# Ten input-projection pairs per layer as seven block products each, with weight sums on GpSimd

### What is the reference?

```python
h = modulate(rms_norm_2(x, norm1_g), shift1, scale1)   # 256 x 1024
p = h @ w_in                                           # 1024 -> 5376 columns
p_ret, p_rwkv, p_conv = slices of p                    # 2048, 1792, 1536 columns
q, k, v, g = jnp.split(p_ret, 4, axis=-1)
y_ret  = retention(q, k, v, g, positions, ret_gn_g)    # rotary on q and k, chunks of 128
y_rwkv = rwkv7_time_mix(p_rwkv, ...)                   # mixing, low-rank products, recurrence
y_conv = short_conv(p_conv, conv_w)
gates  = jax.nn.sigmoid(h @ w_gate + b_gate)           # 1024 -> 3072 columns
merged = sum(gates_i * (y_i @ w_branch[i]))
x = x + gate1 * (merged @ w_o)
x = x + gate2 * hier_moe(modulate(rms_norm_2(x, norm2_g), shift2, scale2), ...)  # 32 experts, 2 per token
```

### Which lines change?

Pairs 11 to 20 of each layer's input projection are computed as one level of Strassen's scheme (Winograd's form). The 1024 input channels are split in two, the 256 columns in two and the 256 tokens in two, and seven products of half size in each dimension take the place of eight: 28 products of 128 columns for a pair in place of 16 of 256 columns. GpSimd computes four sums of `hT` once a layer and, for each such pair, four sums of weight blocks (128x512 elements each) into two sets of buffers. The pair needs a second bank for a corner that is read three times by ScalarE, and VectorE joins the corners with three additions. The sine and cosine tables of the rotary embedding are computed earlier; the single wait for the two activations ahead of the low-rank products is split in two; one copy for the second layer's first pair and two semaphores are moved or merged; three idle products, which do no work, are added per layer around the routing of the experts (3 become 4, and 2 new ones behind).

```diff
+SEVEN = tuple(range(11, 21))
...
 def pair_after(l, p):
-    n = (PAIRS - 1) * l + p - 2
+    n = USE_AT[l, p]
     return n % BANKS, n // BANKS + 1
...
+                def seven_products(p, h, o, n):
+                    g = seven_at(l, p)
+                    s1, s2, s4 = WS[g % 2]
+                    t1, t2, t3, t4 = HSUM
+                    z, y1, w, y = regions(o)
+                    m = n + 1
+                    x = acc[m % BANKS][:, 0:P]
...
+                    def product(dst, lhs, rhs, first=False):
+                        for k in range(4):
+                            ins = mul(dst, lhs[:, k, :], rhs[:, k, :], first and k == 0, False, skip_group_check=True)
+                        return ins
...
+                    if h == 0:
+                        if m >= BANKS:
+                            pe.wait_ge(dense_read[m % BANKS], m // BANKS)
+                        product(x, w_block(p, 0, 0), h_block(0, 0), True).then_inc(sems["corner_full"], 1)
+                        product(z, w_block(p, 1, 0), h_block(1, 0), True)
+                        pe.wait_ge(sems["sums_ready"], sums_at(l, p) + 1)
+                        product(y, s1, t1)
+                        pe.wait_ge(sems["sums_ready"], sums_at(l, p) + 2)
+                        pe.wait_ge(sems["corner_read"], 2 * g + 1)
+                        product(x, s2, t2).then_inc(sems["corner_full"], 1)
+                    else:
+                        product(w, w_block(p, 1, 1), t4)
+                        pe.wait_ge(sems["sums_ready"], sums_at(l, p) + 3)
+                        product(y1, s4, h_block(1, 1)).then_inc(dense_full[n % BANKS], 1)
+                        pe.wait_ge(sems["sums_ready"], sums_at(l, p) + 4)
+                        pe.wait_ge(sems["corner_read"], 2 * g + 2)
+                        product(x, w_block(p, 0, 1), t3).then_inc(dense_full[m % BANKS], 1)
...
                 pe.wait_ge(sems["small_loaded"], L.nxt("small_loaded", 48))
-                pe.wait_ge(sems["lora_in"], L.nxt("lora_in", 2))
                 n0 = BANK_AT[f"lora{l}"]
                 for g in range(3):
+                    if g != 1:
+                        pe.wait_ge(sems["lora_in"], L.nxt("lora_in"))
...
-                idle_products(acc[pair_after(l, OVER_PAIR)[0]], 3)
+                idle_products(acc[pair_after(l, OVER_PAIR)[0]], 4)
...
+                idle_products(acc[pair_after(l, OVER_PAIR)[0]], 2)
...
+                def joined(p):
+                    b, full = pair_after(l, p)
+                    m, copied = sum_after(l, p)
+                    o, c = acc[b], CORNERS[seven_at(l, p) % 2]
+                    f0, f1 = (PR[:, in_tiles(p), :][:, h, :] for h in range(2))
+                    dve.wait_ge(dense_full[b], full)
+                    dve.wait_ge(dense_read[m], copied)
+                    v.tensor_tensor(f0, c[:, 0:2 * P], o[:, 0:2 * P], ALU.add)
+                    step(v.tensor_tensor(two(f1), bcast(c[:, 2 * P:3 * P], 2), two(o[:, 2 * P:4 * P]), ALU.add))
+                    v.tensor_tensor(f0[:, P:2 * P], f0[:, P:2 * P], o[:, 3 * P:4 * P], ALU.add).then_inc(dense_read[b], 1)
...
                     step(v.tensor_tensor(x, x, part(PART), ALU.add))
+                    if j >= 2 and j % 2 == 0:
+                        joined(10 + j // 2)
                     if 5 <= j < 9:
...
+                def corners_out(p):
+                    g = seven_at(l, p)
+                    if p in SEVEN[2:]:
+                        b, full = pair_after(l, SEVEN[SEVEN.index(p) - 2])
+                        act.wait_ge(dense_read[b], full)
+                    m, full = sum_after(l, p)
+                    x, c = acc[m][:, 0:P], CORNERS[g % 2]
+                    act.wait_ge(sems["corner_full"], 2 * g + 1)
+                    f(c[:, 0:P], x, ACT.Copy).then_inc(sems["corner_read"], 1)
+                    act.wait_ge(sems["corner_full"], 2 * g + 2)
+                    f(c[:, P:2 * P], x, ACT.Copy).then_inc(sems["corner_read"], 1)
+                    act.wait_ge(dense_full[m], full)
+                    f(c[:, 2 * P:3 * P], x, ACT.Copy).then_inc(dense_read[m], 1)
...
+            def column_sums(l, p):
...
+                if n >= 2:
+                    b, full = pair_after(*((l, SEVEN[SEVEN.index(p) - 2]) if p in SEVEN[2:] else (l - 1, SEVEN[SEVEN.index(p) - 2])))
+                    pool.wait_ge(dense_full[b], full)
+                s1, s2, s4 = WS[n % 2]
+                a11, a12, a21, a22 = w_block(p, 0, 0), w_block(p, 1, 0), w_block(p, 0, 1), w_block(p, 1, 1)
+                g.tensor_tensor(s1, a21, a22, ALU.add).then_inc(sems["sums_ready"], 1)
+                pool.wait_ge(sems["sums_ready"], sums_at(l, p) + 1)
+                g.tensor_tensor(s2, s1, a11, ALU.subtract).then_inc(sems["sums_ready"], 1)
+                pool.wait_ge(sems["sums_ready"], sums_at(l, p) + 2)
+                g.tensor_tensor(s4, a12, s2, ALU.subtract).then_inc(sems["sums_ready"], 1)
+                pool.wait_ge(sems["sums_ready"], sums_at(l, p) + 3)
+                g.tensor_tensor(a21, a11, a21, ALU.subtract).then_inc(sems["sums_ready"], 1)
+                pool.wait_ge(sems["sums_ready"], sums_at(l, p) + 4)
...
                 pool.wait_ge(sems["rw_ops"], l + 1)
                 nc.gpsimd.memset(S1[0:64, 256:512], 0.0)
                 nc.gpsimd.memset(S1[64:128, 0:256], 0.0).then_inc(sems["cleared"], 1)
+                pool.wait_ge(sems["cleared"], l + 4)
+                for p in SEVEN:
+                    column_sums(l, p)
```

More of the change, by code:

```diff
@@ L236, in nxt, with seven_at, sums_at @@
         return self.seen[name]
+def seven_at(l, p):
+    return len(SEVEN) * l + SEVEN.index(p)
+def sums_at(l, p=None):
+    return 4 * (len(SEVEN) + 1) * l + (0 if p is None else 4 * (SEVEN.index(p) + 1))
+USE_AT, _n = {}, 0
+for _l in range(DEPTH):
+    for _p in range((2, 1)[_l], PAIRS):
+        USE_AT[_l, _p] = _n
+        _n += 1 + (_p in SEVEN)
 def filled(n, i=0):
@@ L256, in pair_after, with sum_after @@
 def pair_after(l, p):
-    n = (PAIRS - 1) * l + p - 2
+    n = USE_AT[l, p]
+    return n % BANKS, n // BANKS + 1
+def sum_after(l, p):
+    n = USE_AT[l, p] + 1
     return n % BANKS, n // BANKS + 1
@@ L294, in build @@
         sm = sb("sm", [P, 512])
+        hsum3 = sb("hsum3", [P, 512])
         CW, W2, W3, ASG = 256, 320, 384, 448
@@ L336, in build @@
             "ff_full", "ff_read", "ff_act", "asum_ready", "down_done", "combined", "down_turned", "kr_rope", "kr_spread", "q_roped",
-            "c_sig", "c_silu", "ada_loaded0", "ada_loaded1", "ada_summed", "mod_done", "rot_in", "rot_tables", "swapped",
+            "c_sig", "ada_loaded0", "ada_loaded1", "ada_summed", "mod_done", "rot_in", "rot_tables", "swapped",
             "ahead_in", "g_sig", "ret_kq", "ret_norm", "head_var", "head_std",
             "mixed", "lora_in", "decay_sum", "decay_exp", "kk_sq", "kk_sqrt", "rw_bonus", "rw_ops",
-            "v_mixed", "row_ready", "x_new", "rw_norm", "y_conv", "cleared", "branch_done", "merged",
+            "v_mixed", "row_ready", "x_new", "rw_norm", "y_conv", "cleared", "branch_done", "merged", "sums_ready", "corner_full", "corner_read",
             "router_max", "perm_ready", "sq_summed", "route_rstd", "router_exp", "router_w", "moe_sig",
@@ L354, in build @@
         spill = [{n: ctx.enter_context(nc.semaphore(f"{n}_{l}")) for n in
-                  ("spill_stored", "spill_cw", "spill_slot0", "spill_slot1", "spill_slot2", "spill_full", "spill_read", "spill_turned", "spill_x", "spill_sig", "spill_gated",
+                  ("spill_stored", "spill_slot0", "spill_slot1", "spill_slot2", "spill_full", "spill_read", "spill_turned", "spill_x", "spill_sig", "spill_gated",
                    "spill_h", "spill_down")} for l in range(DEPTH)]
@@ L451, in sel, with h_block, w_block, regions @@
             return t[:, g % 2, tt * P:(tt + 1) * P]
+        k4 = lambda ap: ap.rearrange("p (k n) -> p k n", k=4)
+        HSUM = [k4(flat(GT[:, 10:12, :])), k4(flat(GT[:, 22:24, :])), k4(hsum3[:, :]), k4(flat(POOL_CD[:, 78:80, :]))]
+        WS = [[k4(flat(YB[:, 6 * b + 2 * r:6 * b + 2 * r + 2, :])) for r in range(3)] for b in range(2)]
+        CORNERS = [small_w[:, 640:1024], flat(stat[:, :, :])[:, 0:384]]
+        def h_block(kb, t):
+            return hT[:, 4 * kb:4 * kb + 4, t * P:(t + 1) * P]
+        def w_block(p, kb, h):
+            W = ring[2 + p // 2 % 2][:, 0:(SLOT if p < 20 else 2048)].rearrange("p (k n) -> p k n", k=KT)
+            c = (2 * (p % 2) + h) * P
+            return W[:, 4 * kb:4 * kb + 4, c:c + P]
+        def regions(o):
+            return (o[:, j * P:(j + 1) * P] for j in range(4))
         DIAG = small_w[:, :].rearrange("p (k n) -> p k n", k=KT)
@@ L608, in weights @@
                     else:
-                        b, full = pair_after(l, LAST_PAIR[q - 2])
+                        p = LAST_PAIR[q - 2]
+                        b, full = sum_after(l, p) if p in SEVEN else pair_after(l, p)
                         sp.wait_ge(dense_full[b], full)
```

(56 more changed lines are left out.)

### What did one profiled run look like?

The page is one execution under the profiler, slowest core; times in us unless marked ns, Lnnn a source line. Parts: engine busy times, 40 slices in busy tenths (PEclk is TensorE's granted clock), DMA queues, the critical chain, the costliest instruction groups (busy, mean ns, idle before and its releaser), DMA issues.

```text
span 2394.3 us, 29418 instructions
## 1 busy us (share of the span) xinstructions
PE 2260.5 (94%) x12866; PEld 1507.3 (63%) x12866; DVE 673.2 (28%) x1225; ACT 400.3 (17%) x787; POOL 392.0 (16%) x347
## 2 busy tenths in 40 slices
PE   9999999999999999999988888899999999888878
PEld 8776676676668888888333333378888863333324
DVE  5532224423215733423100000044443221000001
ACT  4320113621013320211000000033112020000001
POOL 2387631258752000000000000000000000000000
PEclk9999999999999999999999999999999999999999
DMA  7377731358752332349999999953232799999998
GB/s 275 116 310 284 303 137 66 127 220 343 302 191 80 109 141 89 106 163 401 420 428 428 427 428 427 415 193 132 100 111 103 282 396 427 428 427 428 428 426 318
DMA packets 136844, 654.67 MB, mean 273 GB/s; under 512 B 9864, under 2 KB 15112, under 8 KB 108168
## 3 DMA queue, kind: packets, MB, share of 16 engines
q1 hardware_dynamic: 136712, 652.72, 68.1%
HBM read 651.64 MB, written 1.05 MB: 273 GB/s over the span
## 4 chain that ended last, share of the span: by engine, by line
PE 73%; DMA 21%; DVE 3%; ACT 1%; SPq 1%; issue 1%; POOL 0%; DVEq 0%; ACTq 0%
PE bank L744 72%; DMA ring<-in_w_exp_up 9%; DMA PRGT<-in_w_exp_up 5%; DMA PRGT<-in_w_exp_down 4%; DMA PRGT<-in_w_exp_gate 3%; SPq L658 1%; ACT R L3210 1%; PE bank L1339 0%; DVE sm L2083 0%; POOL PRGT L3308 0%; DVE PRGT L2409 0%; DMA R<-in_x 0%; ACT SQ L3250 0%; PE bank L930 0%; DVE PRGT L2077 0%
## 5 line engine op out<-in xcount | busy, mean ns | idle before, releaser
L744 PE MATMUL bank<-hT,ring 128*128 128x256 f32 x3296 | 733.8, 380 | 0.0
L744 PEld LDWEIGHTS bank<-hT,ring 128*128 128x128 f32 x3296 | 619.8, 190 | 100.2 <-issue 15.3
L744 PE MATMUL bank<-PRGT,R 128*32 128x512 f32 x1120 | 274.9, 608 | 30.6 <-DMA PRGT<-in_w_exp_up 20.1
L744 PE MATMUL bank<-ring,R 128*32 128x512 f32 (+1 forms) x992 | 248.4, 584 | 33.2 <-DMA ring<-in_w_exp_up 18.2
L3386 POOL TENSOR_TENSOR SQ<-xT 128x512 f32<-128x512 f32 x4 | 4.2, 1056 | 1470.6 <-DVE xT L2801 1470.3
L744 PE MATMUL bank<-PRGT,SQ 128*32 128x512 f32 (+2 forms) x864 | 193.9, 530 | 17.3 <-ACT SQ L3250 12.2
L744 PE MATMUL bank<-PRGT,ring 128*128 128x256 f32 (+5 forms) x1136 | 197.0, 373 | 0.6 <-ACT PRGT L3007 0.6
L744 PEld LDWEIGHTS bank<-PRGT,R 128*32 128x32 f32 x1120 | 74.5, 112 | 195.4 <-issue 194.9
L744 PEld LDWEIGHTS bank<-PRGT,ring 128*128 128x128 f32 (+3 forms) x1136 | 163.2, 172 | 31.6 <-issue 3.1
L744 PE MATMUL bank<-ring,SQ 128*32 128x512 f32 (+2 forms) x640 | 167.1, 519 | 8.3 <-ACT SQ L3250 8.3
L744 PEld LDWEIGHTS bank<-ring,R 128*32 128x32 f32 (+1 forms) x992 | 68.4, 114 | 159.4 <-issue 159.1
(11 more groups left out here) (400 smaller groups left out, 2148.6 us busy)
## 6 DMA issues: line engine op xcount, KB each, us to landing
PRGT<-in_w_exp_gate SPq DMA_DIRECT2D x42, 2048.0 KB, 31.9
ring<-in_w_exp_up SPq DMA_DIRECT2D x36, 2048.0 KB, 31.9
ring<-in_mlp_w SPq DMA_DIRECT2D x32, 2048.0 KB, 8.7
PRGT<-in_w_exp_down SPq DMA_DIRECT2D x30, 2048.0 KB, 31.3
PRGT<-in_w_exp_up SPq DMA_DIRECT2D x28, 2048.0 KB, 31.9
PRGT<-in_w_ada SPq DMA_DIRECT2D x32, 1536.0 KB, 11.7
ring<-in_w_exp_down SPq DMA_DIRECT2D x24, 2048.0 KB, 33.5
ring<-in_w_exp_gate SPq DMA_DIRECT2D x22, 2048.0 KB, 32.3
```

Of the source, the lines that this page charges most:

```text
L744: return mm(o, lhsT=lhsT, rhs=rhs, start=first, stop=last, **kw)
```

### What were the times without the change?

| what | value |
|---|---|
| time, median of 3 (lowest to highest) | 2396.29 us (2395.72 to 2397.76) |
| the profiled execution's own time | 2396.13 us |
| its span | 2394.3 us |
| PE busy | 2260.5 us, 94% |
| DVE busy | 673.2 us, 28% |
| ACT busy | 400.3 us, 17% |
| POOL busy | 392.0 us, 16% |
| granted TensorE clock, mean | 0.991 |
| HBM traffic | 654.67 MB, mean 273 GB/s |

### What was predicted before the run?

TensorE was taken as the bound, 94% busy. Of 13.4 us saved over twenty pairs about 4 stay, plus 1.22 us and part of 0.7 from waits: 2391 us, range 2384 to 2400.

### What happened to the run time?

Run time went up by 0.83%.

The changed kernel takes 2417.14 us (median of 6 runs, 2415.06 to 2417.77) against 2396.82 us before (2395.72 to 2397.76, 6 runs): a ratio of 1.0083, 95% interval 1.0073 to 1.0094.

The account below looks back on a forecast made before the run.

Parts of the forecast that it names:

- GpSimd needs four sums a pair ... so it keeps ahead: Strassen pairs: four GpSimd sums at 1.27 us each take 5.1 us, less than TensorE's 6.2 us and up.
- to set the pace of those steps already: Rotary steps before the change: VectorE's row ends at 877.01 us and TensorE's weight load starts at 877.07.
- strongest way to a slower kernel: VectorE slows GpSimd to 1.8 us a sum, 7.2 a pair; TensorE waits in most pairs; end near 2403 us.
- The block products of a pair: TensorE, each Strassen pair: 28 products of 128 columns take 6.23 us against 6.90, saving 0.67 us with every release free.
- The collision in the rotary steps: Long first half collides with three joining additions, about 1.2 us; four steps take about 17 us against 14.7, losing 3.6 a layer.
- The stall at the fourth swap: In the chain of small steps, the swap waits for a join and holds the next corner copy back: 0.9 us lost.
- the forecast's own terms (6.7 less 3.6, 0.9 and 0.5): Per layer: 6.7 us gained, less 3.6 in rotary steps, 0.9 at the fourth swap, 0.5 for scattered releases; about 2 stay.
- The small parts: Splitting the activation wait and moving tables out saves 1.22 us idle ahead of layer 0's low-rank products, part of a later 0.7.
- The later wait of 0.71 us: Idle time after layer 0's low-rank products; part of its 0.7 us should be saved by the split wait and moved tables.

Follow-up runs that it names:

- the small parts alone: Kernel before with only earlier rotary tables, the split activation wait, layer 1's copy moved and three more idle products per layer, no Strassen or sums: 2393.72 us against 2396.70.

### Why was the prediction wrong?

**The main cause.** GpSimd's sums slow VectorE, and TensorE waits for VectorE in these stretches. With the sums cut to one column and everything else of the change in place, the kernel took 2386.65 us in place of 2417.14; with the sums put into the kernel before, and no block products, it took 2431.69 in place of 2395.74. So in the changed kernel the sums cost about 30 us, and the rest of the change gains 9. An operation of VectorE on two SBUF tensors of 512 columns took 1.64 us beside a sum and 0.69 us without one. The Trainium skill's page "SBUF — State Buffer", section "Who interferes with whom", states this rule: a VectorE instruction with two SBUF inputs contends with a GpSimd instruction that reads SBUF, one in a two-port mode, which tensor_scalar can enter, contends with GpSimd too, and "it's an exclusive lock". The traces agree with it: a join that reads one operand from PSUM took 287 ns with sums and 288 without, and a tensor_scalar row of 192 columns took 1318 ns in place of 320.

**The step that failed** was "GpSimd needs four sums a pair ... so it keeps ahead". It is true as it stands: each of the four sums has a median of 1.27 to 1.28 us, the longest took 2.13, and the list of what TensorE's products waited for has no weight sum. But it priced only GpSimd's own pace. What the sums do to VectorE was put at nothing, without a reason, and it cost the 30 us. Most of the sums fell on the chains of small steps, where TensorE needs a row from VectorE for each step. The prediction added VectorE's own work there: it put the four rotary steps, in which VectorE also turns the queries and keys, at about 17 us, from 14.7. With the sums they took 24.8. It also took VectorE to set the pace of those steps already. VectorE was only just in time: the rotary steps took 14.73 us in the kernel before, and the first four of the chain, without rotary work, 862.57 - 847.86 = 14.71. The prediction's strongest way to a slower kernel had the contention turned round: VectorE was to slow GpSimd to 1.8 us a sum, with an end near 2403 us. In the rotary steps GpSimd lost 0.1 to 0.3 us a sum, VectorE 0.9 to 1.1 us an operation.

**The clock** was no term at all. Before, TensorE hardly stood still in the dense stage: from 780 to 900 us it was busy for at least 39.29 of each 40 us. In the changed kernel waits of 3.45, 4.86 and 4.14 us are each followed by products at a granted clock of 0.50 (9.02 us for 4.70 at the low-rank products), and idle products in six waits gave 9.1 us back. Not every such wait pulls the clock down: in the kernel before with the sums alone, a wait of 3.49 us in layer 0's rotary steps left the clock at 1.00 over the next 4.8 us, and one of 3.37 us in the same steps was followed by 0.69 over 5.2 us. And in the changed kernel a wait of only 2.36 us was followed by 0.57 over 3.5 us. The Trainium skill's page "TensorE: Matmul & The Clock Gate", section "What's actually happening", states that a clock gate passes 2.4 GHz to a busy array and 1.2 GHz to an idle one. Here the granted clock was 0.50 over the 9 us behind the wait of 3.45 us, 0.89 in two 40 us windows, and 1.00 in the same windows with idle products in the waits.

**What held.** The block products of a pair: 6.23 us were forecast (28 products of 128 columns); where nothing waits, a first half takes 920.47 - 916.89 = 3.58 and a second 914.76 - 912.08 = 2.68 us, 6.26 together, against 6.90. The collision in the rotary steps, the four small steps in which VectorE also turns the queries and keys: without the sums they took 16.1 us, forecast 17, before 14.7. The stall at the fourth swap, where ScalarE waits for a join and the next corner copy comes late: 0.60 us in each layer, forecast 0.9; in layer 0 it is 0.60 without the sums too. The block products' net gain without the sums is about 6 us (9.1 less the 3.0 of the small parts alone), forecast 4; the forecast's own terms (6.7 less 3.6, 0.9 and 0.5) add up to 1.7 us a layer, 3.4 in all.

**The small parts** were forecast to save 1.2 us and part of 0.7; alone they gave 3.0 (interval 0.5 to 4.8, from the ratio 0.9980 to 0.9998 of 2396.7). In their trace 1.24 us came ahead of the low-rank products, as forecast. The later wait of 0.71 us did not shrink, so that step missed, and what was gained behind layer 1's steps (1.4 us in the trace) was not foreseen. In the change the split of the wait and the moved tables could not help: the idle time that they were to remove grew from 1.22 to 3.45 us, because the four sums of `hT` ran just then and VectorE's two scalar_tensor_tensor operations took 2.20 us in place of 0.87. With those four sums moved to a later place the change took 2412.17 us.

**What stays open.** The kernel before with the sums alone lost 36 us in its timed runs and 31 in its trace; the other 5 are not explained. The runs that were not profiled had a lower mean clock, so the clock may be the cause, but no trace shows it. Why a wait of 3.49 us left the clock alone and shorter ones did not is open too. The transposes behind the 4.86 us wait of layer 0 and the steps were not tried with the weight sums moved elsewhere, so whether any place for them keeps the 9 us is not shown.

### What carries over to other kernels?

Work given to an idle GpSimd is not free when VectorE is on the path that sets the pace: list VectorE's operations in that stretch, mark those that read only SBUF, and add to each of them what is left of a running GpSimd operation. The additions with one operand in PSUM stood beside GpSimd's work here at no cost (287 ns against 288). And a wait of TensorE of 2.4 to 4.9 us can cost more than itself, since in all but one of the waits told of here the products behind it ran at a lower clock; idle products in the wait show how much of it is the clock.

### What was not expected of the hardware?

The size of a VectorE operation hardly matters beside GpSimd. In layer 0 of the kernel after, the timeline has the same two operations twice, first with no sum and then beside sums:

```profile
823.63 0.16 DVE L2437 TENSOR_SCALAR SQ<-PRGT 128x4 f32<-128x4 f32 x1
823.83 1.67 DVE L2439 SCALAR_TENSOR_TENSOR PRGT<-SQ,vec,PRGT 128x256 f32<-128x256 f32 x4
...
834.00 1.61 POOL L3523 TENSOR_TENSOR PRGT<-ring 128x512 f32<-128x512 f32 x1
834.41 1.23 DVE L2437 TENSOR_SCALAR SQ<-PRGT 128x4 f32<-128x4 f32 x1
835.68 4.75 DVE L2439 SCALAR_TENSOR_TENSOR PRGT<-SQ,vec,PRGT 128x256 f32<-128x256 f32 x4
835.69 1.26 POOL L3525 TENSOR_TENSOR PRGT<-PRGT,ring 128x512 f32<-128x512 f32 x1
```

Four elements a partition take 1.23 us in place of 0.16, ending when GpSimd's sum ends (835.64 and 835.61), and four operations of 256 columns take 4.75 us in place of 1.67. So a chain of many short operations suffers most: each may wait for a whole sum. The two groups lose 1.07 and 3.08 us, 4.15 together, and that is what TensorE's wait behind them grew by, from 0.71 us in the kernel before to 4.86. Four sums, begun by GpSimd from 834.00 to 838.43 us, did it.
